# The router chain of a two-layer trunk: score shift on TensorE, sigmoid read from the banks, the last turned half copied by two engines, ties by one comparison

## The chip, the cores and the metric

The kernel runs on one core of one Trainium2 chip. The metric is the device time of one execution in microseconds (us), as the median of several runs. Five engines work side by side and meet through semaphores: TensorE (PE in the rows; PEld is its weight load), VectorE (DVE), ScalarE (ACT), GpSimd (POOL) and SyncE (SP), which here issues the large loads. Matmul results stand in eight PSUM banks of 512 f32 columns on each of 128 partitions.

## The reference, cut to what matters

The reference is a decoder trunk of two layers over 256 tokens of width 1024. Each layer has a mixer (attention, gating, convolution, output projection), a LayerNorm, and then a mixture of 16 experts, with a LayerNorm behind it. The change is in the router, between the first LayerNorm and the experts:

```python
h = layer_norm(DEEPNORM_ALPHA * h + mix, ln_mix_g[l], ln_mix_b[l])
scores = jax.nn.sigmoid((hf @ w_router).astype(jnp.float32))
biased = (scores + router_bias).reshape(n, N_EXPERT_GROUPS, EXPERTS_PER_GROUP)
grp_score = jnp.sum(lax.top_k(biased, TOP_K)[0], axis=-1)
grp = jnp.argmax(grp_score, axis=-1)
in_grp = jnp.take_along_axis(biased, grp[:, None, None], axis=1)[:, 0]
_, local = lax.top_k(in_grp, TOP_K)
```

So each token gets the best of four groups of four experts, and in it the best two experts; of equal values the earlier one wins. The gates are the two scores, divided by their sum. All expert weights (48 units of 2 MB for each layer) are streamed from HBM.

## The kernel before, in words

The 256 tokens are two tiles (b = 0, 1) of 128 tokens on the partitions. The order on each engine is written out by hand, one block for each engine; semaphores tie the blocks together. SyncE streams the weights, in units of 2 MB, into a ring of nine slots; it issues the load of a unit when PE has signalled that the unit nine before it is used up. In the expert stage PE takes one unit after the other (`gate_up`, L649; `down`, L670).

The stretch between the output projection (L515) and the first expert product runs like this in each layer. DVE adds the residual to each half tile and takes its statistics (`residual`, L1324 and L1327; `norm_variance`, L1245 and L1246); POOL makes the inverse deviation `rstd` (L1143). PE transposes the eight 128x128 chunks of each tile of h, not yet normalised (`turn`, L479); four chunks fill a bank. ACT copies three of the four half tiles to `xT` (L975) and DVE the fourth, the second half of tile 1 (L1272). PE multiplies each chunk with its slice of the router weights; four chunks lie side by side as strips of 32 partitions (L881). ACT copies the strips out (L981), and PE adds the four strips by a product with a 0/1 matrix (`fold`, L886).

Since h was not normalised, `router_scores` on DVE repairs the scores: with the mean, the bank and a row of sums of the weights (L1427), then with `rstd` and a row of shifts (L1430), for each tile. ACT takes the sigmoid of both tiles at once, with the sign turned (L1118). Then `routing` on DVE adds the bias (L1358), forms sums of pairs (L1383, L1388), and ranks: `against` compares each value with the three others of its four, greater (L1367) and equal (L1368); `earlier` keeps an equality only for an earlier one (L1373); `rank_sum` counts both parts (L1377). The same three steps run on the scores of the groups. L1399 writes the mask of chosen experts.

From the mask, PE counts for each expert how many earlier tokens chose it (five small bf16 products, L892 to L896), DVE makes slot numbers (L1406) and from them 0/1 matrices (`pick`, L1455), and PE gathers the tokens of the first pair of experts (L582, 16 products with the rounded part n_hi of the normalised rows and 16 with the rest, n_lo). n_hi comes from ACT (L995), n_lo from DVE (L1436). ACT moves the gathered tokens to SBUF (`xe`, L1018), and the first expert product starts.

While PE would wait in this stretch, `keep_clock` (L471) runs products of ones that nobody reads: 18 between the fold and the mask, and 6 between the counts and the gather.

Of the kernel before, what the change touches and what calls it, by code (L numbers as in the profile page):

```python
# [17 lines left out]
P = 128  # L18
# [44 lines left out]
KEEP_START, KEEP_ROUTER, KEEP_SLOTS, KEEP_TURN = 14, 18, 6, 12  # L63
# [8 lines left out]
TR_ACT, TR_DVE = TURNED + 3, TURNED + 1  # L72
# [22 lines left out]
def small_table(ln_in_g, ln_in_b, conv_w, conv_b, sg_b, ln_mix_g, ln_mix_b, w_router, router_bias, ln_ffn_g, ln_ffn_b):  # L95
# [9 lines left out]
    t[:, T_TIE:T_TIE + 16] = (np.arange(4)[None, :] < np.arange(4)[:, None]).reshape(-1)  # L105
# [48 lines left out]
def trunk(nc, x, units, small_cols, order_cols, ln_rows, branch_rows, sgw_cols, out):  # L154
    with ExitStack() as ctx:
# [190 lines left out]
        score_in = sem("score_in")  # L346
# [120 lines left out]
        def _(pe):  # L467
# [13 lines left out]

            def sum_strips():
# [261 lines left out]
            def layer(l):  # L744
# [129 lines left out]
                for b in range(TB):  # L874
                    pe.wait_ge(residual_ready, 2 * TB * l + TB + b + 1)
                    turn(h, b)
                for b in range(TB):
                    wait_xT(l, b)
                    for c in range(KC):
                        q = c % 4 * STRIP  # L880
# [44 lines left out]
        def _(act):  # L925
# [46 lines left out]
            def half_turned(l, b, half):  # L972

                act.wait_ge(tr_pe, 4 * (3 * l + 2) + 2 * b + half + 1)
                act.activation(xT[:, 4 * half:4 * half + 4, b * P:(b + 1) * P],  # L975
                               bank[2 * b + half][:, :].rearrange("p (c t) -> p c t", c=4), ACT.Copy).then_inc(tr_act, 1)
# [20 lines left out]
            def experts(l, ps, pairs, rnd, it):  # L997
# [24 lines left out]
                for j in range(pairs):  # L1022
# [20 lines left out]
                    if ps.main and j == 0:  # L1043
# [6 lines left out]
                           ACT.Copy).then_inc(shift_copied, 1)  # L1050
            for l in range(DEPTH):
# [165 lines left out]
        def _(dve):  # L1217
# [51 lines left out]
            def half_turned(l, b):  # L1269

                dve.wait_ge(tr_pe, 4 * (3 * l + 2) + 2 * b + 2)
                dve.tensor_copy(xT[:, 4:8, b * P:(b + 1) * P], bank[2 * b + 1][:, :].rearrange("p (c t) -> p c t", c=4))\  # L1272
                   .then_inc(tr_dve, 1)
# [78 lines left out]
            def routing(l):  # L1352
# [4 lines left out]
                dve.wait_ge(router_sig, l + 1)  # L1357
                step(dve.tensor_tensor(biased[:, :, :], score[:, :, :],  # L1358
                                       r_bias[:, :].unsqueeze(1).to_broadcast([P, TB, EXPERTS]), ALU.add))

                def against(v, n):

                    v = v.rearrange("p (g j) -> p g j", j=4)
                    them = v.unsqueeze(2).to_broadcast([P, n, 4, 4])
                    one = v.unsqueeze(3).to_broadcast([P, n, 4, 4])
                    over, equal = (cmp[:, i, 0:16 * n].rearrange("p (g i j) -> p g i j", i=4, j=4) for i in range(2))
# [3 lines left out]
                def earlier(n):  # L1370

                    equal = cmp[:, 1, 0:16 * n].rearrange("p (g i j) -> p g i j", i=4, j=4)
                    return dve.tensor_tensor(equal, equal, tie.unsqueeze(1).to_broadcast([P, n, 4, 4]), ALU.mult)  # L1373
# [6 lines left out]
                v = bi.rearrange("p (g j) -> p g j", j=PER_GROUP)  # L1380
# [317 lines left out]
```

## Time and profile before

| | us |
|---|---|
| median of three runs | 658.72 |
| lowest and highest run | 658.54, 659.53 |
| the profiled execution | 658.54 |
| its span in the trace | 656.7 |
| PE busy | 640.2 (97%) |
| DVE busy | 306.2 (47%) |
| ACT busy | 188.0 (29%) |
| DMA, mean over the span | 367 GB/s |

The span is the time from the first to the last instruction of the program in the trace; the execution takes 1.84 us more than it. A busy PE says little here, since the products of `keep_clock` count as busy too. The stretch described above takes from about 107 to 120.4 us in the first layer and from about 427 to 440.5 us in the second.

### The profile page before, as it was taken

To read this page: it belongs to the slowest core of one execution; us is meant where nothing else is said; L and a number is where in the kernel's file an instruction comes from. 1 tells how busy PE (TensorE), PEld (TensorE's weight loads), DVE (VectorE), ACT (ScalarE), POOL (GpSimd) and SP (SyncE) were. 2 spreads that over 40 slices of the span, in tenths; PEclk is the share of its full clock that TensorE was granted. 3 is DMA by queue.
4 is the path that set the end of the run, shared out by engine and by line. 5 is a ranking of instruction groups with operands and counts; after the bars stand their busy time and mean duration, and the time that the engine had idled before them with its cause. 6 is when DMAs were issued, how large, how long until landed. Compare 5 with 4: busy or idle time off the path is not lost.

```text
span 656.7 us, 7900 instructions
## 1 busy us (share of the span) xinstructions
PE 640.2 (97%) x3208; PEld 346.1 (53%) x3208; DVE 306.2 (47%) x598; ACT 188.0 (29%) x373; POOL 126.3 (19%) x118
## 2 busy tenths in 40 slices
PE   7999999999999999999999999999999999999994
PEld 5887786553333443333478888764433344333331
DVE  6598797821232220320548969884032140320326
ACT  3721863241110220101183277341310113100101
POOL 1997000700000000000069940024000000000001
PEclk9999999999999999999999999999999999999998
DMA  9991199899999999999997037988999999999991
GB/s 364 431 379 64 55 431 426 323 430 429 428 425 427 431 427 428 426 428 428 430 427 306 1 112 284 429 377 360 430 428 427 427 428 429 424 430 427 424 415 72
DMA packets 18330, 240.79 MB, mean 367 GB/s; under 512 B 2032, under 2 KB 2160, under 8 KB 3440
## 3 DMA queue, kind: packets, MB, share of 16 engines
q1 hardware_dynamic: 17136, 234.46, 84.6%
q10 hardware_dynamic: 1152, 5.77, 2.3%
q8 instruction: 27, 0.44, 0.3%
q14 instruction: 15, 0.12, 0.0%
HBM read 239.17 MB, written 1.05 MB: 366 GB/s over the span
## 4 chain that ended last, share of the span: by engine, by line
PE 82%; DVE 9%; DMA 5%; ACT 2%; issue 1%; POOL 0%; DVEq 0%
PE bank L649 31%; PE bank L670 16%; PE bank L541 12%; PE bank L698 5%; DMA ring<-in_units 5%; PE bank L762 4%; DVE w_split L1298 3%; PE bank L622 2%; PE bank L515 2%; PE bank L602 2%; PE bank L471 2%; PE bank L582 1%; PE bank L529 1%; PE bank L659 1%; DVE h L1338 1%
## 5 line engine op out<-in xcount | busy, mean ns | idle before, releaser
L649 PE MATMUL bank<-ring,xe 128*64 128x512 f32 x1024 | 223.6, 593 | 0.3 <-DMA ring<-in_units 0.3
L649 PEld LDWEIGHTS bank<-ring,xe 128*64 128x64 f32 x1024 | 74.4, 137 | 142.9 <-issue 140.1
L670 PE MATMUL bank<-ring,area_b 128*64 128x512 f32 x512 | 113.8, 596 | 0.2
L1497 DVE TENSOR_TENSOR area_b<-area_b,bank 128x512 f32<-128x512 f32 x16 | 11.0, 687 | 209.2 <-PE bank L649 209.2
L1143 POOL TENSOR_TENSOR rstd<-var_eps,half_neg 128x1 f32<-128x1 f32 x18 | 11.9, 665 | 490.5 <-DVE var_eps L1246 490.5
L1172 POOL TENSOR_TENSOR in_lo<-ring,in_hi 128x512 fp32r<-128x512 f32 x60 | 75.8, 1313 | 9.8 <-ACT in_hi L958 9.7
L670 PEld LDWEIGHTS bank<-ring,area_b 128*64 128x64 f32 x512 | 35.2, 137 | 66.7 <-issue 64.9
L1517 DVE SCALAR_TENSOR_TENSOR y_lo<-bank,slot_gate,y_hi 128x512 fp32r<-128x512 f32 x32 | 24.0, 751 | 85.0 <-ACT y_hi L1041 85.0
L1027 ACT ACTIVATE area_b<-bank 128x512 f32<-128x512 f32 x16 | 9.6, 597 | 163.4 <-PE bank L649 163.4
L1041 ACT ACTIVATE y_hi<-bank,slot_gate 128x512 fp32r<-128x512 f32 x32 | 22.0, 687 | 96.4 <-PE bank L670 96.4
L541 PE MATMUL bank<-in_hi,xi_hi 128*128 128x512 f32 x120 | 47.5, 396 | 0.0
L541 PE MATMUL bank<-in_lo,xi_hi 128*128 128x512 f32 x120 | 46.8, 390 | 0.0
L541 PE MATMUL bank<-in_hi,xi_lo 128*128 128x512 f32 x120 | 46.7, 389 | 0.0
L1571 DVE SCALAR_TENSOR_TENSOR bank<-mix,small,bank 128x256 f32<-128x256 f32 x116 | 45.6, 484 | 0.0
L958 ACT ACTIVATE in_hi<-ring 128x512 fp32r<-128x512 f32 x60 | 32.5, 628 | 36.1 <-PE bank L541 31.2
L515 PE MATMUL bank<-w_split,x_hi 128*128 128x512 f32 x128 | 39.9, 393 | 0.9 <-DVE w_split L1298 0.8
L1475 DVE TENSOR_TENSOR h<-h,bank 128x512 f32<-128x512 f32 x60 | 38.3, 680 | 1.7 <-PE bank L698 1.7
L1018 ACT ACTIVATE xe<-bank,small 128x128 f32<-128x128 f32 (+2 forms) x48 | 29.0, 639 | 33.7 <-PE bank L622 15.6
L698 PE MATMUL bank<-y_hi,back 128*128 128x512 f32 x64 | 29.2, 457 | 0.1
L762 PE MATMUL bank<-xT_area,ring 128*128 128x256 f32 x128 | 28.1, 380 | 0.7 <-ACT xT_area L936 0.7
L515 PEld LDWEIGHTS bank<-w_split,x_hi 128*128 128x128 f32 x128 | 23.7, 188 | 7.1 <-DVE w_split L1298 1.6
L762 PEld LDWEIGHTS bank<-xT_area,ring 128*128 128x128 f32 x128 | 24.2, 190 | 4.1 <-issue 0.9
(181 smaller groups left out, 737.6 us busy)
## 6 DMA issues: line engine op xcount, KB each, us to landing
ring<-in_units SPq DMA_DIRECT2D x109, 2048.0 KB, 23.2
ln_par<-in_ln_rows ACTq DMA_DIRECT2D x4, 1024.0 KB, 8.9
ring<-in_units SPq DMA_DIRECT2D x2, 1024.0 KB, 8.1
h<-in_x SPq DMA_DIRECT2D x2, 512.0 KB, 4.1
piece_area<-in_branch_rows ACTq DMA_DIRECT2D x2, 512.0 KB, 4.9
ln_par<-in_ln_rows SPq DMA_DIRECT2D x1, 1024.0 KB, 35.8
piece_area<-in_sgw_cols ACTq DMA_DIRECT2D x2, 256.0 KB, 5.1
out<-h SPq DMA_DIRECT2D x1, 512.0 KB, 2.7
```

The costliest lines, as they stand in the source:

```text
L515: mm = pe.matmul(bank[4 + 2 * b + n][:, :], x[:, k0, b * P:(b + 1) * P], w[:, part, :], start=k0 == 0 and k == 0, stop=k0 == KC - 1 and k ...
L541: mm = pe.matmul(dst[:, :], x[:, c, b * P:(b + 1) * P], w, start=c == 0 and k == 0, stop=c == KC - 1 and k == 2)
L649: mm = pe.matmul(bank[2 + m][e * SLOTS:(e + 1) * SLOTS, :], xe[:, k, at + e * SLOTS:at + (e + 1) * SLOTS], w[:, c, m, e, :], start=k == 0, ...
L670: mm = pe.matmul(bank[5 + n][e * SLOTS:(e + 1) * SLOTS, :], hidT[:, k, e * SLOTS:(e + 1) * SLOTS], w[:, k, e, :], start=k == 0, stop=k == ...
L698: mm = pe.matmul(bank[banks[k]][:, :], back[:, b, :], part[:, n * BANK:(n + 1) * BANK], start=part is y_hi and not rows_in_bank, stop=part ...
L762: mm = pe.matmul(bank[4 + k // 2][:, (k % 2) * SEQ:(k % 2 + 1) * SEQ], w[:, 1 - k // 2, c, (k % 2) * P:(k % 2 + 1) * P], xT[:, c, :], star ...
L958: act.activation(in_hi[i][:, :], unit_at(n)[:, i % KC * BANK:(i % KC + 1) * BANK], ACT.Copy)\
L1018: act.activation(xe[:, c, at], src, ACT.Identity, scale=col_par[:, 2 * l + 1, 0, c:c + 1], bias=col_par[:, 2 * l + 1, 1, c:c + 1])\
L1172: pool.tensor_tensor(in_lo[at][:, cols], ring[:, at, cols], in_hi[i][:, :].bitcast(F32), ALU.subtract).then_inc(in_lo_ready, 1)
L1475: dve.tensor_tensor(a, a, bank[COMB_BANKS[k]][:, :], ALU.add).then_inc(s["added"], 1)
L1517: dve.scalar_tensor_tensor(out=y_lo[:, half], in0=bank[5 + n][:, :], scalar=slot_gate[:, j % 2:j % 2 + 1], in1=y_hi[:, half].bitcast(F32), ...
L1571: ins = dve.scalar_tensor_tensor(out=(conv if k == TAPS - 1 else sums)[:, cb, :], in0=src, scalar=tap, in1=sums[:, cb, :], op0=ALU.mult, o ...
```

## The change

The diff does five things. Line numbers of the changed kernel are other ones than those before.

- The mean and shift of the router scores no longer come after the fold on DVE. `router_shift` makes them ahead, from mean, variance and `rstd` (two DVE instructions for each tile), and PE adds them into the bank by a product with the identity, ahead of the fold, which adds onto it.
- ACT reads the bank itself, with `rstd` as the scale of the sigmoid, one instruction for each tile. `router_scores` is gone.
- The last turned half (second half of tile 1) goes in two parts: ACT copies chunks 4 and 5, DVE chunks 6 and 7, which PE turns into another bank (7). PE waits for them chunk by chunk.
- The comparison is one subtraction and one comparison of the difference with a table (0, or -2e-38 where an earlier one wins ties), in place of greater, equal and a product; the count runs over half as many elements.
- The slot numbers of both tiles are one instruction, and so is the first `pick`. `keep_clock` runs 12 and 4 products in place of 18 and 6.

```diff
-KEEP_START, KEEP_ROUTER, KEEP_SLOTS, KEEP_TURN = 14, 18, 6, 12
+KEEP_START, KEEP_ROUTER, KEEP_SLOTS, KEEP_TURN = 14, 12, 4, 12
...
+            def turn_last(src, b):
+                for c in range(KC):
+                    dst = bank[LAST_TURN_BANK if c >= 6 else 2 * b + c // 4]
+                    mm = pe.transpose(dst[:, c % 4 * P:(c % 4 + 1) * P], src[:, b, c * P:(c + 1) * P], ident)
+                    if c in (3, 5):
+                        mm.then_inc(tr_pe, 1)
+                mm.then_inc(last_turned, 1)
...
-            def wait_xT(l, b):
-                pe.wait_ge(tr_act, TR_ACT * l + TURNED + 2 + b)
-                if b == TB - 1:
+            def wait_xT(l, b, c):
+                if b == 0 and c == 0:
+                    pe.wait_ge(tr_act, TR_ACT * l + TURNED + 2)
+                elif b == 1 and c == 0:
+                    pe.wait_ge(tr_act, TR_ACT * l + TURNED + 3)
+                elif b == 1 and c == 4:
+                    pe.wait_ge(tr_act, TR_ACT * l + TURNED + 4)
+                elif b == 1 and c == 6:
                     pe.wait_ge(tr_dve, TR_DVE * (l + 1))
...
                 for b in range(TB):
+                    pe.wait_ge(score_shift, TB * l + b + 1)
+                    pe.matmul(bank[SCORE_BANKS[b]][:, 64:64 + EXPERTS], ident, slot[:, b, :], start=True, stop=False)
                     pe.wait_ge(strips_copied, TB * l + b + 1)
-                    pe.matmul(bank[(5, 4)[b]][:, 64:64 + EXPERTS], part_logits[:, b, :], fold,
-                              start=True, stop=True).then_inc(router_pe, 1)
+                    pe.matmul(bank[SCORE_BANKS[b]][:, 64:64 + EXPERTS], part_logits[:, b, :], fold,
+                              start=False, stop=True).then_inc(router_pe, 1)
                 keep_clock(2, KEEP_ROUTER)
...
                 half_turned(l, 1, 0)
+                half_turned(l, 1, 1)
                 strips_out(l, 0)
                 strips_out(l, 1)
-                act.wait_ge(score_in, TB * (l + 1))
-                act.activation(score[:, :, :], rt_e[:, :, :], ACT.Sigmoid, scale=-1.0).then_inc(router_sig, 1)
+                for b in range(TB):
+                    i = TB + l * LN_TILES + 2 * TB + b
+                    act.wait_ge(router_pe, TB * l + b + 1)
+                    act.activation(score[:, b, :], bank[SCORE_BANKS[b]][:, 64:64 + EXPERTS], ACT.Sigmoid,
+                                   scale=rstd[:, i:i + 1]).then_inc(router_sig, 1)
...
-                    dve.tensor_tensor(over, them, one, ALU.is_gt)
-                    return dve.tensor_tensor(equal, them, one, ALU.is_equal)
...
+                    return dve.tensor_tensor(beaten(n), v.unsqueeze(2).to_broadcast([P, n, 4, 4]),
+                                             v.unsqueeze(3).to_broadcast([P, n, 4, 4]), ALU.subtract)
+                def with_ties(n):
+                    return dve.tensor_tensor(beaten(n), beaten(n), tie.unsqueeze(1).to_broadcast([P, n, 4, 4]), ALU.is_gt)
                 def rank_sum(dst, n):
-                    return dve.tensor_reduce(dst, cmp[:, :, 0:16 * n].rearrange("p i (x j) -> p x i j", j=4), AX_XY, ALU.add)
+                    return dve.tensor_reduce(dst, cmp[:, 0, 0:16 * n].rearrange("p (x j) -> p x j", j=4), AX_X, ALU.add)
...
-            def router_scores(l, b, i):
...
+            def router_shift(l, b, i):
+                dve.wait_ge(ln_rstd, i + 1)
+                step(dve.tensor_scalar(gate[:, b, :], router_rows[:, l, 1, :], var_eps[:, i:i + 1], rstd[:, i:i + 1],
+                                       ALU.mult, ALU.mult))
+                dve.scalar_tensor_tensor(out=slot[:, b, :], in0=router_rows[:, l, 0, :], scalar=mv[:, b, 0:1],
+                                         in1=gate[:, b, :], op0=ALU.mult, op1=ALU.subtract).then_inc(score_shift, 1)
...
+                    if ps.main and g == 0 and e0 == 0:
+                        nums = slot[:, :, e0:e1]
+                        dve.tensor_tensor(pick[:, :, 0:n * SLOTS].rearrange("p b (e s) -> p b e s", s=SLOTS),
...
                 norm_center(i0, h[:, 0, :], 0)
+                router_shift(l, 0, i0)
                 step(residual(l, 1, 1))
                 i1 = norm_variance(1, 2)
                 half_turned(l, 1)
+                router_shift(l, 1, i1)
                 norm_center(i1, h[:, 1, :], 1)
-                router_scores(l, 0, i0)
-                router_scores(l, 1, i1)
                 routing(l)
```

On DVE, from the residual of tile 1's second half (`h<-h,bank`) to the bias of the router, the order before was this:

```order
L1324 SCALAR_TENSOR_TENSOR h<-h,bank 128x512 [waits chunk_used]
L1327 BN_STATS stats<-h 128x6 [waits residual_ready]
L1245 BN_AGGR mv<-stats 128x2 [waits dve_step]
L1246 TENSOR_SCALAR var_eps<-mv 128x1 [waits dve_step]
L1272 COPY xT_area<-bank 128x4x128 [waits tr_pe]
L1260 TENSOR_SCALAR mix<-h,mv,rstd 128x1024 [waits ln_rstd]
L1427 SCALAR_TENSOR_TENSOR area_b<-router_rows,mv,bank 128x16 [waits router_pe,shift_copied]
L1430 SCALAR_TENSOR_TENSOR area_b<-area_b,rstd,router_rows 128x16 [waits dve_step]
L1427 SCALAR_TENSOR_TENSOR area_b<-router_rows,mv,bank 128x16 [waits router_pe]
L1430 SCALAR_TENSOR_TENSOR area_b<-area_b,rstd,router_rows 128x16 [waits dve_step]
L1358 TENSOR_TENSOR area_b<-area_b,small 128x32 [waits router_sig]
```

The same place on DVE now, where `gate` and `slot` serve as room for the shift:

```order
L1450 TENSOR_SCALAR gate<-router_rows,var_eps,rstd 128x16 [waits ln_rstd,shift_copied]
L1452 SCALAR_TENSOR_TENSOR slot<-router_rows,mv,gate 128x16 [waits dve_step]
L1349 SCALAR_TENSOR_TENSOR h<-h,bank 128x512 [waits chunk_used]
L1352 BN_STATS stats<-h 128x6 [waits residual_ready]
L1270 BN_AGGR mv<-stats 128x2 [waits dve_step]
L1271 TENSOR_SCALAR var_eps<-mv 128x1 [waits dve_step]
L1297 COPY xT_area<-bank 128x2x128 [waits last_turned]
L1450 TENSOR_SCALAR gate<-router_rows,var_eps,rstd 128x16 [waits ln_rstd]
L1452 SCALAR_TENSOR_TENSOR slot<-router_rows,mv,gate 128x16 [waits dve_step]
L1285 TENSOR_SCALAR mix<-h,mv,rstd 128x1024 [waits ln_rstd]
L1383 TENSOR_TENSOR area_b<-area_b,small 128x32 [waits router_sig]
```

The four instructions that stood behind the fold (waits router_pe) are gone; four that wait for `rstd` alone stand ahead of it, two of them ahead of the residual of tile 1.

On PE, from the router products of tile 1 (`xT_area,small 32x128`) to the counts (`mask_row`), the order before was this:

```order
L881 MATMUL bank<-xT_area,small 32x128 [waits tr_dve,tr_act]
L881 MATMUL bank<-xT_area,small 32x128 x7
L886 MATMUL bank<-small,area_a 128x16 [waits strips_copied] x2
L471 MATMUL bank<-ones_bf 128x512 x18
L892 MATMUL bank<-mask_row,before_bf 128x16 [waits casts,mask_ready]
```

The same place on PE now, with the shift as `slot,small` (small holds the identity):

```order
L899 MATMUL bank<-xT_area,small 32x128 [waits tr_act]
L899 MATMUL bank<-xT_area,small 32x128 x3
L899 MATMUL bank<-xT_area,small 32x128 [waits tr_act]
L899 MATMUL bank<-xT_area,small 32x128
L899 MATMUL bank<-xT_area,small 32x128 [waits tr_dve]
L899 MATMUL bank<-xT_area,small 32x128
L904 MATMUL bank<-slot,small 128x16 [waits score_shift]
L906 MATMUL bank<-small,area_a 128x16 [waits strips_copied]
L904 MATMUL bank<-slot,small 128x16 [waits score_shift]
L906 MATMUL bank<-small,area_a 128x16 [waits strips_copied]
L475 MATMUL bank<-ones_bf 128x512 x12
L912 MATMUL bank<-mask_row,before_bf 128x16 [waits casts,mask_ready]
```

One wait for the whole of tile 1 has become three, and two products with the identity stand between the strips and the folds.

## Rows read from the trace of the kernel before

**Rows 1.** Chain of waits, first layer's router: start us, length us, what.

```profile
109.17 0.70 DVE xT_area L1272
...
110.00 0.68 PE bank L881 x16
...
110.70 0.29 ACT area_a L981
...
111.03 0.40 PE bank L886 x2
111.43 3.89 PE bank L471 x18
...
116.91 3.52 PE bank L582 x32
```

**Rows 2.** Chain of waits near the end of the program.

```profile
598.74 30.85 DMA ring<-in_units
```

**Rows 3.** Stretches: busy us by engine, granted TensorE clock, DMA share, GB/s.

```profile
120.00:128.00 8.00, 8.00 (x40) 3.46 (x41) 7.86 (x8) 3.98 (x9) 7.84 (x4) 1.00 0.59 206
440.00:448.00 8.00, 8.00 (x41) 3.56 (x42) 7.86 (x8) 4.09 (x9) 7.84 (x4) 1.00 0.54 180
```

**Rows 4.** PE's timeline: start us, length us, instruction, count, idle time before.

```profile
107.09 2.03 PE L479 MATMUL bank<-small,h 128*128 128x128 f32 x16
109.06 0.64 PE L881 MATMUL bank<-xT_area,small 128*32 128x128 f32 x16
...
110.58 0.85 PE L886 MATMUL bank<-small,area_a 128*128 128x16 f32 x4
...
115.46 1.46 PE L471 MATMUL bank<-ones_bf 128*128 128x512 bf16 x6
```

**Rows 5.** ACT in the first router.

```profile
107.73 1.60 ACT L975 ACTIVATE xT_area<-bank 128x512 f32<-128x512 f32 x3 [7.34 <-PE bank L479]
109.77 0.28 ACT L981 ACTIVATE area_a<-bank 128x128 f32<-128x128 f32 x1 [0.44 <-PE bank L881]
...
112.04 0.23 ACT L1118 ACTIVATE area_b<-area_b 128x32 f32<-128x32 f32 x1 [1.06 <-DVE area_b L1430]
```

**Rows 6.** Groups of one shape on ACT: count, busy us, mean ns, idle before.

```profile
L1018 ACT ACTIVATE xe<-bank,small 128x128 f32<-128x128 f32 x16 | 5.8, 467 | 11.3 <-PE bank L582 11.3
```

**Rows 7.** DVE in the first router.

```profile
112.30 0.19 DVE L1358 TENSOR_TENSOR area_b<-area_b,small 128x32 f32<-128x32 f32 x1 [0.30 <-ACT area_b L1118]
...
112.80 0.29 DVE L1367 TENSOR_TENSOR area_b<-area_b 128x128 f32<-128x128 f32 x1
113.00 0.28 DVE L1368 TENSOR_TENSOR area_b<-area_b 128x128 f32<-128x128 f32 x1
...
113.32 0.29 DVE L1373 TENSOR_TENSOR area_b<-area_b,small 128x128 f32<-128x128 f32 x1
113.65 0.42 DVE L1377 TENSOR_REDUCE area_b<-area_b 128x32 f32<-128x256 f32 x1
114.17 0.19 DVE L1367 TENSOR_TENSOR area_b<-gsum 128x32 f32<-128x32 f32 x1
114.28 0.18 DVE L1368 TENSOR_TENSOR area_b<-gsum 128x32 f32<-128x32 f32 x1
...
114.82 0.22 DVE L1377 TENSOR_REDUCE gsum<-area_b 128x8 f32<-128x64 f32 x1
115.07 0.19 DVE L1399 SCALAR_TENSOR_TENSOR mask_row<-gsum,area_b 128x32 bf16<-128x32 f32 x1
115.72 0.26 DVE L1406 SCALAR_TENSOR_TENSOR slot<-bank,mask_row 128x16 f32<-128x16 f32 x2 [0.45 <-PE bank L896]
116.01 0.50 DVE L1455 TENSOR_TENSOR pick<-small,slot 128x128 fp32r<-128x128 f32 x2
```

**Rows 8.** Stretches around PE's last products; columns as in Rows 3.

```profile
646.97:652.40 5.43, 0.46 (x2) 0.02 (x1) 5.26 (x9) 1.19 (x2) 1.84 (x2) 1.00 0.03 8
652.40:656.70 4.30, 0.00 (x0) 0.00 (x0) 1.78 (x3) 0.00 (x0) 0.00 (x0) 0.50 0.63 244
```

More of the change, by code:

```diff
@@ L71 @@
 TURNED = 4 * TB
-TR_ACT, TR_DVE = TURNED + 3, TURNED + 1
+TR_ACT, TR_DVE = TURNED + 4, TURNED + 1
+LAST_TURN_BANK = 7
+SCORE_BANKS = (5, 0)
+TIE = -2e-38
 T_WRT = 0
@@ L104, in small_table @@
     t[:, T_IOTA:T_IOTA + SLOTS] = 1 + np.arange(SLOTS)
-    t[:, T_TIE:T_TIE + 16] = (np.arange(4)[None, :] < np.arange(4)[:, None]).reshape(-1)
+    t[:, T_TIE:T_TIE + 16] = np.where(np.arange(4)[None, :] < np.arange(4)[:, None], TIE, 0.0).reshape(-1)
     r = np.arange(P)
@@ L974, in half_turned @@
                 act.wait_ge(tr_pe, 4 * (3 * l + 2) + 2 * b + half + 1)
-                act.activation(xT[:, 4 * half:4 * half + 4, b * P:(b + 1) * P],
-                               bank[2 * b + half][:, :].rearrange("p (c t) -> p c t", c=4), ACT.Copy).then_inc(tr_act, 1)
+                n = 2 if b == 1 and half == 1 else 4
+                act.activation(xT[:, 4 * half:4 * half + n, b * P:(b + 1) * P],
+                               bank[2 * b + half][:, 0:n * P].rearrange("p (c t) -> p c t", c=n), ACT.Copy).then_inc(tr_act, 1)
             def strips_out(l, b):
@@ L1049, in _ @@
             act.activation(strip_sums[:, :, :], bank[5][:, 0:2 * DEPTH].rearrange("p (l i) -> p l i", l=DEPTH),
-                           ACT.Copy).then_inc(shift_copied, 1)
+                           ACT.Copy, scale=-1.0).then_inc(shift_copied, 1)
             for l in range(DEPTH):
@@ L1355, in routing, with beaten @@
                 ra = rank[:, :, :].rearrange("p b e -> p (b e)")
[L1357 removed]
+                dve.wait_ge(router_sig, TB * (l + 1))
                 step(dve.tensor_tensor(biased[:, :, :], score[:, :, :],
                                        r_bias[:, :].unsqueeze(1).to_broadcast([P, TB, EXPERTS]), ALU.add))
+                def beaten(n):
+                    return cmp[:, 0, 0:16 * n].rearrange("p (g i j) -> p g i j", i=4, j=4)
                 def against(v, n):
                     v = v.rearrange("p (g j) -> p g j", j=4)
[L1364 to L1373 removed]
+                    return dve.tensor_tensor(beaten(n), v.unsqueeze(2).to_broadcast([P, n, 4, 4]),
+                                             v.unsqueeze(3).to_broadcast([P, n, 4, 4]), ALU.subtract)
+                def with_ties(n):
+                    return dve.tensor_tensor(beaten(n), beaten(n), tie.unsqueeze(1).to_broadcast([P, n, 4, 4]), ALU.is_gt)
                 def rank_sum(dst, n):
[L1377 removed]
+                    return dve.tensor_reduce(dst, cmp[:, 0, 0:16 * n].rearrange("p (x j) -> p x j", j=4), AX_X, ALU.add)
                 groups = TB * EGROUPS
                 v = bi.rearrange("p (g j) -> p g j", j=PER_GROUP)
+                compared = mark(against(bi, groups))
                 at = 0
@@ L1385, in routing @@
                     at += PER_GROUP - d
-                compared = mark(against(bi, groups))
+                dve.wait_ge(dve_step, compared)
+                tied = mark(with_ties(groups))
                 dve.wait_ge(dve_step, two_summed)
                 group_scored = mark(dve.tensor_reduce(gsum[:, 0, :], two_sums[:, :, :], AX_X, ALU.max))
-                dve.wait_ge(dve_step, compared)
-                step(earlier(groups))
+                dve.wait_ge(dve_step, tied)
                 ranked = mark(rank_sum(ra, groups))
@@ L1394, in routing @@
                 step(against(gsum[:, 0, :], TB))
-                mark(earlier(TB))
+                mark(with_ties(TB))
                 step(dve.tensor_scalar(se, ra, 2.0, None, ALU.is_lt))
@@ L1404, in routing @@
                 dve.wait_ge(before_pe, l + 1)
-                for b in range(TB):
-                    ins = dve.scalar_tensor_tensor(out=slot[:, b, :], in0=bank[5][:, b * 16:(b + 1) * 16], scalar=1.0,
-                                                   in1=mask_row[:, b, :], op0=ALU.add, op1=ALU.mult)
-                step(ins)
+                step(dve.scalar_tensor_tensor(out=slot[:, :, :], in0=bank[5][:, 0:2 * EXPERTS].rearrange("p (b e) -> p b e", b=TB),
+                                              scalar=1.0, in1=mask_row[:, :, :], op0=ALU.add, op1=ALU.mult))
             def gates(l):
```

28 lines of the change are left out of this document (13 added, 15 removed).

## The prediction, made before the changed kernel ran

> **What bounds the kernel now.** I began with the chain of waits over the whole program and looked for the stretch that the diff touches. In the first layer the chain passes from a DVE copy through the router products, an ACT copy and the fold into 18 unread products and on to the gather, L582 [rows 1]; the second layer repeats it link for link. So every link from the last turned half to the gather sets the end, and what follows, the expert stage, starts when the gather is through. Two things in that chain need care. It follows PE's own queue where PE was busy, so the 18 products (3.89 us, 0.216 each) stand where the real releaser is DVE: the mask ends at 115.07 + 0.19 = 115.26 [rows 7], when these products are all but over (111.43 + 3.89 = 115.32). Here both end together, so both must get shorter. Behind the counts it is different: six unread products from 115.46 at 0.216 hold PE until 116.75 [rows 4], while the first pick begins at 116.01 and both are done at 116.51 [rows 7]. There PE's filler ends last.
>
> Then I asked whether time won here reaches the end. Late in the second layer the chain holds a link of 30.85 us on the weight stream [rows 2]: PE has caught up with the loads. A faster router would then be worth nothing, unless the stream too starts earlier. The stretches around the first expert products show that it does: DMA is busy 0.59 and 0.54 of 8 us [rows 3], so it stands still for 8 x 0.41 = 3.28 us and 8 x 0.46 = 3.68 us, with its nine slots full, until PE frees the first. An earlier first product frees it earlier, and up to those 3.28 us stream and PE move together.
>
> **The change, step by step (first layer; the second repeats it).**
>
> *Last turned half.* PE's transposes end at 107.09 + 2.03 = 109.12 [rows 4], before and after. DVE then copied 512 columns in 0.69; tile 1's products began at 110.00, 0.13 behind its end [rows 1, 4]. Now DVE copies 256 columns. The trace has no such plain copy of a bank; its bounds are 0.29 (a DVE instruction of 128 columns [rows 7]) and 0.69. Half of 512 at the slope between these two gives 0.42, which I take: done at 109.60. ACT's part is bounded by 0.28 (128 columns) and 1.60 / 3 = 0.53 (512 columns) [rows 5]; linear between, 0.36. ACT's third copy ends at 107.73 + 1.60 = 109.33, so the fourth ends near 109.67. Chunks 0 to 3 of tile 1 need only the third copy and follow tile 0's products (from 109.06, 0.64 long) at once; chunks 4 to 7 start near 109.80. All eight took 0.64 from first start to last end; for four I take 0.44, since most of it is the length of the last one. So the strips are ready near 110.24 instead of 110.64. Won: 0.40. ACT's copy of tile 0's strips (109.77) has its input no earlier than before, and ACT is free by then.
>
> *Shift on PE.* Two products with the identity are added, of 128 weight columns and 16 moving ones. A fold is the same shape: two passes, 0.40 from its start to its end when it stands alone [rows 1]. Back to back, passes with 128 weight columns cost less: 32 take 3.52 us in the gather, 0.11 each [rows 1]. The bounds for one product are 0 (hidden while PE waits for ACT) and 0.40; I take 0.22. Four products, eight passes: the first starts 0.06 before the strips end, as the fold did (110.58 [rows 4]), at 110.18; the last pass starts at 110.18 + 7 x 0.11 = 110.95 and, with the 0.29 of one pass on top (0.40 less 0.11), ends at 111.24. ACT's copy of tile 1's strips, done at 110.24 + 0.06 + 0.28 = 110.58, is then not late; PE is. Before, the fold ended at 111.03 + 0.40 = 111.43. Won so far: 0.19.
>
> The four new DVE instructions are hidden. Each is about as long as the smallest DVE rows, 0.19 [rows 7], a pair with the wait between them some 0.5. The first pair runs behind tile 0's normalisation, where DVE waits for the last products of the projection; without that wait it would cost its 0.5 on the path. The second pair needs POOL's `rstd` and the half copy (109.60), so it ends near 110.2; the identity product of tile 1 stands behind four passes, at 110.18 + 4 x 0.11 = 110.62, and would be late only if `rstd` came after 110.1. Tile 1's normalisation moves behind this pair; ACT needs it only after the sigmoids, near 111.5, and DVE has nothing else until then.
>
> *Sigmoid.* Between fold and bias stood the repair of both tiles on DVE and one sigmoid: 112.30 - 111.43 = 0.87 [rows 1, 7]. Now ACT reads the bank as soon as the fold is done. A plain ACT copy of 128 columns costs 0.28 [rows 5], one with two per-partition operands 0.47 [rows 6], so each operand adds about 0.09; the sigmoid with one of them and only 16 columns lies between 0.23 (the old one, from SBUF [rows 5]) and 0.37. I take 0.27. Tile 0's sigmoid is over by then. With 0.07 for the two hand-overs (what lies between the end of the old sigmoid, 112.04 + 0.23, and the bias is 0.03; the other I take as 0.04) the bias begins at 111.24 + 0.27 + 0.07 = 111.58. Won so far: 0.72.
>
> *Ties.* Before, the product with the tie table began 1.02 after the bias (113.32) and the count of 256 elements took 0.42 [rows 7]. The first comparison began 0.50 after it, and the second 0.20 later. Now one of these, the subtraction, is left (ahead of the pair sums, which moves nothing), so the tie comparison begins at 0.70: 0.32 won. The count runs over 128 elements; between 0.42 for 256 and 0.22 for 64, 0.29: 0.13 won. In the round of the groups one comparison goes (114.28 - 114.17 = 0.11) and the count has 32 elements, 0.03 less. Sum 0.59. The mask begins at 115.07 - 0.72 - 0.59 = 113.76. PE's 12 products start near 111.06 and end at 111.06 + 12 x 0.216 = 113.65: the mask is now the later one, by some 0.3 us with its own length. What covered the chain is gone, but nothing is delayed.
>
> *Slots and pick.* From mask to slot 0.65 as before: 114.41. One instruction for both tiles in place of two (0.29 from slot to pick before) gives, with 0.19 and a hand-over of 0.04, the pick at 114.64. The joint pick has 256 columns; bounds are one old pick, 0.29, and two, 0.58; 0.42, near their middle. Done at 115.06, and PE sees it near 115.12. Four unread products begin 0.39 behind the mask's start as before, at 114.15, and end at 115.01, so the pick decides. Before, PE was free for the gather at 116.75. **Won: 1.63 us a layer.** The gather's second half waits for n_lo, which DVE begins right after the pick in both kernels, under the gather's first half (16 x 0.11 = 1.76 us), so that distance stays.
>
> Two layers: 3.26 us. The profiled execution took 658.54 (span 656.7 and 1.84 around it), which gives 655.28. The median of the runs shown lies 0.18 above that execution, so I say 655.4; the times below are again against 658.54.
>
> **The clock.** In the last stretches of the trace the granted clock is 1.00 up to 652.40, although PE's last product ended near 647, and 0.50 after that [rows 8]: full clock is 2.4 GHz, the half is 1.2. The gaps that the change opens, about 0.3 us before the counts and 0.1 before the gather, come after a stretch of real and unread products, so by these rows the clock stays. The Trainium skill, in "TensorE: Matmul & The Clock Gate", section "Why this matters for your kernels", warns of idle gaps between bursts of products, since they cost the full clock. [...]
>
> **Rivals.**
> 1. *The clock falls (slower).* PE has fewer products between the projection and the gather, the clock drops to half, and the gather runs at 1.2 GHz. Its 3.52 us would be 7.04: 3.52 lost against 1.63 won, for each layer +1.89, in all 662.3. It decides from 1.63 us of loss a layer, about half a gather. Against it: rows 8. Chance 0.05.
> 2. *The weight stream keeps the end (no change).* If the first unit is freed no earlier, PE meets the same loads at the same times: 658.5. For it: the link in rows 2. Against it: the idle 3.28 and 3.68 us of rows 3, about twice the gain. Chance 0.08.
> 3. *The shift on PE does not do what it says.* If each of the four products costs the 0.40 of a lone fold, the last ends at 110.18 + 1.60 = 111.78, later than before; 0.54 of the gain goes: 1.09 a layer, 656.4. For it: PE switches from strips to full width there. Chance 0.15.
>
> The forecast itself has 0.72.
>
> **How the numbers follow.** Low end of the forecast: identity products hidden (0.21 more, then ACT's copy of the strips is late), sigmoid at 0.23 (0.04), pick at 0.29 (0.13 at most, then the filler holds PE): 2.0 a layer, 654.5. High end: rival 3 and a pick of 0.58 (0.16): 0.93 a layer, 656.7. I give 654.2 to 657.1, which leaves out rivals 1 and 2 and a little of either end. A measurement of this kernel can tell about 0.2% (1.3 us) from no change, so faster means under 657.4: 0.87; the same 0.08; slower 0.05.
>
> **What would show it.** After the change: tile 1's router products beginning right behind tile 0's; the bias of the router 0.7 to 0.8 us nearer to the last transpose; 2.18 us from bias to mask in place of 2.77; gather starting 1.6 to 1.7 us earlier, released by the pick; DMA's standstill shorter by as much in both layers; granted clock 1.00. I am wrong if the folds end later than 111.4, if the clock in the gather is under 1.00, or if the gather moves and the end of the expert stage does not.

## The result and the profile after

The changed kernel takes 655.43 us (median of five runs, 655.29 to 656.8); the kernel before took 658.72 (five runs, 658.32 to 659.63). The ratio is 0.9949 with an interval of 0.9932 to 0.9966. The profiled execution took 655.3 us, its span 653.5 against 656.7. The forecast was 655.4 us. A ratio here carries its own interval and is not the quotient of the two medians.

Profiled executions differ by up to 3.3 us in their first 20 us (in half_by_dve, below, the granted clock was 0.50 from 10.0 to 16.8 us, and the last projection product began at 110.07), so stages are counted here from the start of the last projection product, the last work on PE ahead of the transposes: 106.86 us before, 106.78 after (layer 2: 427.01 and 425.44). All values are of layer 1; those of layer 2 lie within 0.05 of them. The two starts, before and after, and the gather's first row before:

```profile
106.86 0.40 PE L515 MATMUL bank<-w_split,x_lo 128*128 128x512 f32 x1
...
106.78 0.40 PE L533 MATMUL bank<-w_split,x_lo 128*128 128x512 f32 x1
...
116.56 2.09 PE L582 MATMUL bank<-pick,n_hi 128*128 128x128 f32 x16
```

| us from the last projection product | before | after | won | forecast |
|---|---|---|---|---|
| strips of tile 1 ready | 3.79 | 3.28 | 0.51 | 0.40 |
| last fold ends | 4.57 | 4.28 | 0.29 | 0.19 |
| bias begins | 5.44 | 4.62 | 0.82 | 0.72 |
| mask begins | 8.21 | 6.79 | 1.42 | 1.31 |
| gather's first product | 9.70 | 8.25 | 1.45 | |
| its second product | 9.95 | 8.39 | 1.56 | |
| gather ends | 13.58 | 12.01 | 1.57 | 1.63 |

The gather's first product is the poorer measure of the two: before, it started beside the end of the last filler, 0.25 ahead of the second product, where it is now 0.14. From the last projection product of layer 1 to that of layer 2 it is 320.15 us before and 318.67 after, and from there to the end 229.72 and 228.04: 1.48 and 1.68 won, and 0.08 by the earlier start (which is none of the change's doing), in sum 3.24.

The chain of waits of the changed kernel in the first router (start us, length us, what) answers to [rows 1]:

```profile
109.05 1.01 PE bank L899 x32
110.06 0.32 PE bank L904 x2
110.38 0.22 PE bank L906 x2
110.60 0.22 PE bank L904 x2
...
111.09 0.28 ACT area_b L1142
...
111.40 0.20 DVE area_b L1383
...
112.74 0.02 DVEq L1419
...
112.80 0.20 DVE area_b L1393
...
113.57 0.20 DVE mask_row L1425
...
113.81 0.18 PE bank L912
...
114.10 0.88 PE bank L475 x4
...
115.02 3.76 PE bank L600 x32
```

The 18 unread products are out of the chain: from fold to mask it now runs through ACT (the sigmoid, L1142) and DVE, and the mask (L1425) releases the counts (L912). All 32 passes of the strips stand in one unbroken piece; tile 1's had started behind a DVE copy. The DVEq row is a wait that stands alone on DVE's queue (L1419, ahead of the second ranking). Ahead of the gather (L600) the chain again follows PE's own queue, into four unread products.

DVE's timeline of the changed kernel (start, length, instruction, in brackets the idle time before it) answers to [rows 7]:

```profile
109.08 0.42 DVE L1297 COPY xT_area<-bank 128x256 f32<-128x256 f32 x1
109.73 0.29 DVE L1450 TENSOR_SCALAR gate<-router_rows,var_eps,rstd 128x16 f32<-128x16 f32 x1 [0.22 <-POOL rstd L1168]
110.06 0.23 DVE L1452 SCALAR_TENSOR_TENSOR slot<-router_rows,mv,gate 128x16 f32<-128x16 f32 x1
...
111.40 0.19 DVE L1383 TENSOR_TENSOR area_b<-area_b,small 128x32 f32<-128x32 f32 x1 [0.38 <-ACT area_b L1142]
...
112.41 0.29 DVE L1402 TENSOR_REDUCE area_b<-area_b 128x32 f32<-128x128 f32 x1
...
113.57 0.19 DVE L1425 SCALAR_TENSOR_TENSOR mask_row<-gsum,area_b 128x32 bf16<-128x32 f32 x1
114.20 0.19 DVE L1431 SCALAR_TENSOR_TENSOR slot<-bank,mask_row 128x32 f32<-128x32 f32 x1 [0.45 <-PE bank L916]
114.50 0.42 DVE L1477 TENSOR_TENSOR pick<-small,slot 128x256 fp32r<-128x256 f32 x1
```

From bias to mask it is 113.57 - 111.40 = 2.17 us, where it was 2.77. The joint pick ends at 114.92. And on PE and ACT:

```profile
113.81 0.18 PE L912 MATMUL bank<-mask_row,before_bf 128*128 128x16 bf16 x1 [0.16 <-DVE mask_row L1425]
113.95 1.02 PE L475 MATMUL bank<-ones_bf 128*128 128x512 bf16 x4
115.02 1.97 PE L600 MATMUL bank<-pick,n_hi 128*128 128x128 f32 x16
```

```profile
111.09 0.28 ACT L1142 ACTIVATE area_b<-bank,rstd 128x16 f32<-128x16 f32 x1 [0.17 <-PE bank L906]
```

Four unread products at 0.216 from 113.95 hold PE until 114.81; the 1.02 of the row goes to the modelled end of the last one. The gather begins at 115.02, 0.10 behind the pick's end, so the pick releases it, and the chain's row of fillers names what runs beside the reason, as it did before the change.

The stretches around the first expert products (busy us by engine, granted clock, DMA share, GB/s), against [rows 3]:

```profile
115.00:119.00 4.00, 3.98 (x34) 3.87 (x36) 4.00 (x4) 0.85 (x3) 1.73 (x1) 1.00 0.98 418
120.00:128.00 8.00, 8.00 (x40) 3.28 (x38) 7.38 (x8) 2.34 (x5) 7.84 (x4) 1.00 0.77 290
440.00:448.00 8.00, 8.00 (x40) 3.28 (x38) 6.04 (x6) 1.01 (x1) 7.76 (x5) 1.00 0.76 285
```

The clock in the gather is full. DMA stands still for 8 x 0.23 = 1.84 and 8 x 0.24 = 1.92 us, where it was 3.28 and 3.68. SyncE's loads of weight units begin again earlier, after and before in layer 1:

```profile
122.44 10.63 SPq L440 DMA_DIRECT2D ring<-in_units  x4
...
124.09 10.63 SPq L436 DMA_DIRECT2D ring<-in_units  x4
```

That is 1.65 us earlier; in layer 2 it is 3.09 (441.10 in place of 444.19), both layers' gains together, and the end of the program moves with them.

### The profile page after: what moved, and what is told of

Its sections match the earlier page's. It is cut to its first block, busy times and chain, and to the rows that moved or that the text cites. A ratio compares the mean times of both kernels' runs of the same rounds, so it can differ in the third digit from the quotient of the medians.

```text
span 653.5 us, 7880 instructions
## 1 busy us (share of the span) xinstructions
PE 638.5 (98%) x3200; PEld 345.5 (53%) x3200; DVE 302.0 (46%) x590; ACT 189.3 (29%) x377; POOL 126.4 (19%) x118
## 4 chain that ended last, share of the span: by engine, by line
PE 77%; DMA 10%; DVE 9%; ACT 2%; issue 1%; POOL 0%; DVEq 0%
PE bank L667 28%; PE bank L688 15%; PE bank L559 12%; DMA ring<-in_units 9%; PE bank L716 5%; PE bank L780 4%; DVE w_split L1323 3%; PE bank L640 2%; PE bank L533 2%; PE bank L620 2%; PE bank L600 1%; PE bank L547 1%; PE bank L677 1%; DVE h L1363 1%; DVE h L1361 1%
```

## The experiments

Each is the changed kernel with one thing undone, left out or altered; before_short_filler alone starts from the kernel before. "Moved" means against the same stage of the changed kernel. "Beside it" is the kernel before, timed together with the run; "the layers" are the two stretches from one last projection product to the next and to the end. Runs timed once are read by their stages and not by their time.

**old_filler18_6.** Is the shorter filler needed, or is the chain's gain there without it?

```diff
-KEEP_START, KEEP_ROUTER, KEEP_SLOTS, KEEP_TURN = 14, 12, 4, 12
+KEEP_START, KEEP_ROUTER, KEEP_SLOTS, KEEP_TURN = 14, 18, 6, 12
```

> The changed kernel with the unread products back at 18 and 6. My theory: the chain and the filler both had to get shorter. The 18 products start at 110.90 and hold PE until 110.90 + 18 x 0.216 = 114.79, so the counts start there instead of 113.81; with six more behind them PE is free for the gather at 116.22 instead of 115.02. 1.2 us a layer lost, 2.4 in all: about 657.8, and nearly all of it reaches the end, since the weight stream starts later by as much. Rival (the filler never counted, PE's queue only seemed to end last): counts at 113.81 and 655.4 as in the changed kernel. Rival (the weight stream has its own pace): the gather moves by 1.2 a layer, the end by less than 0.5 in all.

658.07 us against 659.23 beside it, ratio 0.9978 (0.9960 to 0.9996). PE's timeline:

```profile
114.15 4.04 PE L475 MATMUL bank<-ones_bf 128*128 128x512 bf16 x18
118.03 0.17 PE L912 MATMUL bank<-mask_row,before_bf 128*128 128x16 bf16 x1
```

The counts have no idle time before them: the 18 products hold PE, and the counts come 0.97 later, the gather's second product 1.10 (1.2 expected). The layers are longer by 0.94 and 1.34. So 2.3 of the 3.24 us are there only because the filler was cut with the chain, and a loss ahead of the gather reaches the end.

**before_short_filler.** The opposite corner: the old chain with the short filler.

```diff
-KEEP_START, KEEP_ROUTER, KEEP_SLOTS, KEEP_TURN = 14, 18, 6, 12
+KEEP_START, KEEP_ROUTER, KEEP_SLOTS, KEEP_TURN = 14, 12, 4, 12
```

> The kernel before with only the unread products cut to 12 and 4. My theory: the mask, not the 18 products, released the counts (115.32 stays, with PE idle from 113.87), but the six held the gather: with four it starts at about 116.40 (the first pick ends at 116.30) in place of 116.70. 0.3 a layer, 0.6 in all: 658.1. Rival (PE's queue held both, as the chain of waits draws it): counts earlier by up to 1.3 us, 656 or less.

659.33 against 659.23, ratio 0.9988 (0.9972 to 1.0004).

```profile
115.25 0.18 PE L892 MATMUL bank<-mask_row,before_bf 128*128 128x16 bf16 x1 [1.29 <-DVE mask_row L1399]
```

PE now waits 1.29 us for the mask, but the counts do not move; behind them the gather's second product comes 0.27 earlier, by the two products fewer, and the layers are shorter by 0.27 and 0.25 (0.3 expected). The rival, by which the filler was the chain, falls: DVE set the mask, and the filler was just long enough to hide it.

**no_filler.** The forecast said that the clock stays, whatever PE idles here.

```diff
-KEEP_START, KEEP_ROUTER, KEEP_SLOTS, KEEP_TURN = 14, 12, 4, 12
+KEEP_START, KEEP_ROUTER, KEEP_SLOTS, KEEP_TURN = 14, 0, 0, 12
```

> The changed kernel with no unread products in the router at all (0 and 0). My theory: the granted clock stays at 1.00, since the trace before kept it through a stretch in which PE had almost nothing to do; then nothing on the chain moves (the mask and the pick decide), counts at 113.8, gather at 115.0, 655.4. Rival (the clock falls in the pauses of 2.7 and 0.9 us): a granted clock below 1.00 between 111 and 125 us, the gather's 32 products take up to 7.0 us in place of 3.5, first expert products at 1.19 in place of 0.593 each, and 2 x 3.5 us or more: 662 or later.

667.01 against 659.23, ratio 1.0097 (1.0068 to 1.0126). Up to the pick nothing moved (mask at 6.79, pick over at 8.14), but the gather ends at 14.92 and 15.32 in place of 12.01 and 12.00. PE's timeline and three stretches:

```profile
116.92 0.18 PE L912 MATMUL bank<-mask_row,before_bf 128*128 128x16 bf16 x1 [2.76 <-DVE mask_row L1425]
...
118.14 3.26 PE L600 MATMUL bank<-pick,n_hi 128*128 128x128 f32 x16 [0.93 <-issue]
```

```profile
113.00:118.14 5.14, 1.45 (x22) 1.19 (x14) 3.93 (x19) 2.80 (x6) 0.00 (x0) 1.00 1.01 424
118.14:124.81 6.67, 6.67 (x34) 6.55 (x36) 6.67 (x6) 1.25 (x4) 4.35 (x2) 0.53 0.96 407
124.81:132.00 7.19, 7.19 (x26) 2.21 (x28) 5.70 (x6) 2.94 (x6) 6.95 (x5) 0.72 0.22 48
```

After pauses of 2.76 and 0.93 us the granted clock is 0.53 in the gather, and it is still below full in the stretch after it. In this layer it had been 1.00 through both pauses (the first of the three stretches) and fell inside the gather. The layers are 5.0 and 5.4 us longer, more than the 2.9 and 3.3 of the gather. My theory falls: the first rival's mechanism exists, and it is the short filler that keeps it off.

**filler_0_4 and filler_12_0.** Which of the two pauses does it? One run each, 659.8 before.

```diff
-KEEP_START, KEEP_ROUTER, KEEP_SLOTS, KEEP_TURN = 14, 12, 4, 12
+KEEP_START, KEEP_ROUTER, KEEP_SLOTS, KEEP_TURN = 14, 0, 4, 12   # filler_0_4
+KEEP_START, KEEP_ROUTER, KEEP_SLOTS, KEEP_TURN = 14, 12, 0, 12  # filler_12_0
```

> The changed kernel with no unread products ahead of the counts and four behind them. With none at all the clock fell in the gather. Theory A (the long pause ahead of the counts, 2.8 us, is what costs the clock): it falls again, granted clock 0.50 in the gather and the gather 6.7 us long. Theory B (the products right ahead of the gather hold it): granted clock 1.00 in the gather, 3.76 us.

> The changed kernel with twelve unread products ahead of the counts and none behind them, a pause of 0.9 us ahead of the gather. Theory A (the long pause ahead of the counts is what costs the clock): granted clock 1.00, the gather as in the changed kernel, 3.76 us long and released at the same time by the pick. Theory B: the clock falls in the gather, which takes up to 6.7 us.

filler_0_4 took 667.95 us. Stretches of layer 1, from within the pause ahead of the counts to the gather's end:

```profile
112.40:115.10 2.70, 0.00 (x0) 0.00 (x1) 2.12 (x13) 2.14 (x3) 0.00 (x0) 0.84 0.95 401
115.10:116.56 1.46, 1.46 (x9) 0.63 (x10) 0.94 (x3) 0.00 (x0) 0.00 (x0) 0.50 1.07 449
116.56:123.85 7.29, 7.29 (x36) 7.08 (x36) 7.29 (x6) 1.25 (x4) 5.19 (x3) 0.50 0.86 365
```

The clock fell while PE stood still, and four unread products did not bring it back before the gather; the layers are 5.8 and 5.6 us longer. filler_12_0 took 659.8; the gather of layer 1, and that of layer 2:

```profile
116.37:122.15 5.78, 5.78 (x34) 5.66 (x36) 5.78 (x6) 1.24 (x4) 3.45 (x2) 0.62 1.00 428
438.26:442.02 3.76, 3.76 (x34) 3.68 (x35) 3.76 (x4) 0.63 (x2) 1.51 (x1) 1.00 0.99 423
```

The same instructions behind the same pause of 0.93 us had a mean clock of 0.62 in one layer and 1.00 in the other, and only the first layer is longer, by 3.2 us. So the pause ahead of the counts suffices alone (in both layers of this one run); the one ahead of the gather cost the clock in one layer of two. Neither theory foresaw that, and what the two layers of filler_12_0 had different is open.

**half_by_dve.** How much of the strips' gain is the split copy, how much the wait chunk by chunk? DVE copies the whole half, PE keeps its own waits.

```diff
...
-                dve.wait_ge(last_turned, l + 1)
-                dve.tensor_copy(xT[:, 6:8, b * P:(b + 1) * P],
+                dve.wait_ge(tr_pe, 4 * (3 * l + 2) + 2 * b + 2)
+                dve.tensor_copy(xT[:, 4:8, b * P:(b + 1) * P],
...
```

The lines left out drop ACT's copy of chunks 4 and 5, turn the whole half into one bank again, and let PE wait for DVE at chunk 4.

> The changed kernel with the last turned half copied by DVE alone (512 columns, 0.69 us), but PE still waiting chunk by chunk. My theory: chunks 0 to 3 of tile 1 run at once as now; chunks 4 to 7 wait until 109.08 + 0.69 + 0.14 = 109.92, the strips end near 110.35 in place of 110.06, and since PE is busy from there to the last fold everything up to the gather comes 0.29 later: 0.6 in all, 656.0. Rival (the chunk-wise waits alone make the gain): strips at 110.06 and 655.4. Rival (the copy by two engines is the whole gain of that step): 0.5 a layer, 656.4.

656.62 against 659.23, ratio 0.9947 (0.9926 to 0.9969).

The strips here, and below them those of the changed kernel:

```profile
112.27 1.28 PE L897 MATMUL bank<-xT_area,small 128*32 128x128 f32 x32
...
108.97 1.08 PE L899 MATMUL bank<-xT_area,small 128*32 128x128 f32 x32
```

They take 1.28 us in place of 1.08, and everything behind moved by 0.20 up to the gather's end (0.29 expected); the layers are longer by 0.22 and 0.27. Of 0.51 us won by the strips, 0.20 is the copy and the other 0.31 is what the finer waits give without it. The timed ratio alone cannot tell this from the changed kernel.

**no_shift.** What do the identity products cost on the path? One run.

```diff
-                    pe.matmul(bank[SCORE_BANKS[b]][:, 64:64 + EXPERTS], ident, slot[:, b, :], start=True, stop=False)
...
-                              start=False, stop=True).then_inc(router_pe, 1)
+                              start=True, stop=True).then_inc(router_pe, 1)
```

> The changed kernel without the two identity products on PE, so the mean and shift are missing from the router scores (the DVE instructions that make them stay); the tokens go to somewhat other experts. My theory: PE is busy from the first transpose to the last fold, so the four passes cost on the path what they take until ACT's copy of the strips is the later one: the last fold ends 0.22 earlier (from the last projection product 4.06 in place of 4.28), the gather too. Rival (they are hidden under ACT's copy of the strips): 4.28 stays. Rival 3 of the prediction (a lone fold's 0.40 each): 0.8 earlier, or to ACT's limit.

656.28 against 659.8 beside it. The chain:

```profile
110.44 1.01 PE bank L899 x32
...
111.50 0.37 PE bank L905 x2
...
111.94 0.38 PE bank L905 x2
```

Without the shift both folds stand alone, each with a gap ahead of it: 0.87 us from the strips to the end of the folds. With the shift there are eight passes without a gap in 111.06 - 110.06 = 1.00. The last fold ends 0.14 earlier without it (0.22 expected), and the gather too. But this run is not quite the changed kernel less the shift: both of PE's waits ahead of each fold are left, and one of them now stands alone on its queue. ACT's copy of tile 1's strips, and that wait (L904):

```profile
111.52 0.28 ACT L1001 ACTIVATE area_a<-bank 128x128 f32<-128x128 f32 x1 [0.16 <-PE bank L899]
...
L904 PEldq EVENT_SEMAPHORE  x4: 51/51/51, 111.4 to 430.4; - x4
```

The second fold begins 0.14 behind the end of ACT's copy (111.80), where it was 0.04 in the kernel before [rows 1]. So the shift costs 0.14 us a layer against this run, and some 0.1 more against folds without that wait, which was not run by itself. For that price the stretch from the last fold to the bias falls from 0.87 to 0.34 us.

**old_ties.** The old comparison (greater, equal, product, and the count over both parts); one run.

```diff
-                    return dve.tensor_tensor(beaten(n), v.unsqueeze(2).to_broadcast([P, n, 4, 4]),
-                                             v.unsqueeze(3).to_broadcast([P, n, 4, 4]), ALU.subtract)
+                    dve.tensor_tensor(over, them, one, ALU.is_gt)
+                    return dve.tensor_tensor(equal, them, one, ALU.is_equal)
...
-                    return dve.tensor_tensor(beaten(n), beaten(n), tie.unsqueeze(1).to_broadcast([P, n, 4, 4]), ALU.is_gt)
+                    return dve.tensor_tensor(equal, equal, tie.unsqueeze(1).to_broadcast([P, n, 4, 4]), ALU.mult)
```

> The changed kernel with the comparison of before (greater, equal, product with a 0/1 table, count over twice as many elements). My theory: in the round of the experts the equal adds 0.20 and the longer count 0.13, in the round of the groups 0.11 and 0.03: from bias to mask 2.66 in place of 2.17, and the gather 0.49 later in each layer, 1.0 in all. Rival (the DVE comparisons lie beside PE's unread products): no later gather.

656.59 against 659.8 beside it.

```profile
111.63 0.19 DVE L1383 TENSOR_TENSOR area_b<-area_b,small 128x32 f32<-128x32 f32 x1 [0.38 <-ACT area_b L1142]
...
112.84 0.42 DVE L1402 TENSOR_REDUCE area_b<-area_b 128x32 f32<-128x256 f32 x1
...
114.27 0.19 DVE L1425 SCALAR_TENSOR_TENSOR mask_row<-gsum,area_b 128x32 bf16<-128x32 f32 x1
```

From bias to mask it is 2.64 us, 0.47 more than in the changed kernel (0.49 expected), and the gather ends 0.47 later; the layers are longer by 0.31 and 0.84 (1.0 expected in all). The count over 256 elements takes 0.42 again in place of 0.29.

**two_picks.** The joint pick ended 0.10 before the gather. Was joining it a gain? Here the first pick is two instructions again, one for each tile.

```diff
-                    if ps.main and g == 0 and e0 == 0:
-                        nums = slot[:, :, e0:e1]
-                        dve.tensor_tensor(pick[:, :, 0:n * SLOTS].rearrange("p b (e s) -> p b e s", s=SLOTS),
...
-                        return
```

> The changed kernel with the first pick in two instructions again, one for each tile. In the changed kernel a wait stands by itself ahead of the joint pick, 0.10 from slot to pick where it was 0.03 before, and PE gets both tiles only at its end. Theory: the first of two picks starts 0.06 earlier and ends 0.20 earlier (7.95 after the last projection product, in place of 8.15), the second pick and n_lo are not late, so the gather starts near 8.05 to 8.2 in place of 8.39, 0.2 a layer, 0.4 in all. Rival (the gather's second half then waits for n_lo, which DVE starts no earlier): the start moves and the end of the gather, 12.01, stays.

655.4 us (654.83 to 658.28) against 659.84, ratio 0.9938 (0.9921 to 0.9956).

```profile
114.42 0.19 DVE L1431 SCALAR_TENSOR_TENSOR slot<-bank,mask_row 128x32 f32<-128x32 f32 x1 [0.45 <-PE bank L916]
114.64 0.49 DVE L1477 TENSOR_TENSOR pick<-small,slot 128x128 fp32r<-128x128 f32 x2
```

The pick begins 0.22 behind the slots in place of 0.30, and tile 0's part, all that the gather's first product reads, is over 0.20 earlier; the gather's second product and its end come 0.20 earlier, and the layers are shorter by 0.24 each. PE has no idle time left there: the last filler starts 0.22 us before the gather, its own pace, so filler and pick now end together.

**two_picks_fewer_waits.** The same, one filler less (3), and without two waits of DVE that an earlier wait already covers.

```diff
-KEEP_START, KEEP_ROUTER, KEEP_SLOTS, KEEP_TURN = 14, 12, 4, 12
+KEEP_START, KEEP_ROUTER, KEEP_SLOTS, KEEP_TURN = 14, 12, 3, 12
...
-                dve.wait_ge(dve_step, group_scored)
...
-                    dve.wait_ge(mask_ready, l + 1)
```

> As the run with two picks, and also without two waits that others already imply (for the groups' maximum ahead of the groups' comparison, and for the mask ahead of the slots), and three unread products in place of four ahead of the gather, so that they don't hold it. Theory: each of the two waits costs 0.07 on the path, so the gather starts 0.34 earlier than in the changed kernel, about 0.7 in all: near 0.1% under the changed kernel, which only the trace can tell. Rival (the waits overlap with what the instruction waits for anyway): as with two picks.

655.7 us (654.56 to 657.98) against 659.84, ratio 0.9946 (0.9925 to 0.9967).

```profile
114.17 0.19 DVE L1428 SCALAR_TENSOR_TENSOR slot<-bank,mask_row 128x32 f32<-128x32 f32 x1 [0.38 <-PE bank L916]
114.40 0.49 DVE L1474 TENSOR_TENSOR pick<-small,slot 128x128 fp32r<-128x128 f32 x2
```

The mask is 0.06 earlier, the slots follow it 0.07 sooner, and the gather ends at 11.68, 0.33 before that of the changed kernel. Layer 2 is shorter by 0.29 us; layer 1 by 0.01 only, and why it is not passed on there was not found. Neither version can be told from the changed kernel by its time: both intervals contain 0.9949.

## Why the prediction was right

**The chain.** Up to the mask every stage came out a tenth better than forecast, all of it won at the strips, which gave 0.51 in place of 0.40; the steps from there to the mask came out within 0.01. Behind the mask some 0.16 of the forecast was missing (below). The copies were as computed, DVE's 0.42 and ACT's 0.38 (0.36 forecast); what I had not seen is that PE now runs all 32 passes without a break, in 1.01 us. The forecast began chunks 4 to 7 only at 109.80 and gave them 0.44, as if they were a group of their own. By half_by_dve 0.31 of the 0.51 is there with the finer waits alone.

**The shift.** Eight passes from 110.06 to 111.06 are 0.125 each, near the 0.11 taken from the gather. From the strips to the end of the last fold it is 1.00 in place of 0.78: 0.22 lost, where the forecast had 0.21. no_shift gives only 0.14, because its second fold comes late for ACT's copy by some 0.1, as shown there; that the wait left alone is the reason fits its rows but was not tested. The third rival (0.40 each) is refuted. The new DVE pair of tile 1 ended at 110.29, against 110.2 forecast, and its product came without a gap.

**Sigmoid and ties.** The sigmoid took 0.28 (0.27 forecast), and the bias came 0.34 behind the fold, exactly as forecast. Ties won 0.60 where 0.59 was forecast; old_ties gives back 0.47 of it; the other 0.13 must lie in the order and the waits of the steps around the comparison, which old_ties leaves as changed, and was not taken apart. Reading the banks by ACT was not undone in a run of its own; its 0.53 is the difference of the rows from fold to bias (0.87 and 0.34).

**Slots and pick.** This is the step that was mis-sized. Between mask and slots nothing changed, as forecast; the pick began 0.30 behind the slots (0.23 forecast), because a wait stands alone on DVE's queue ahead of it (L1253):

```profile
L1253 DVEq EVENT_SEMAPHORE  x2: 21/21/21, 114.4 to 433.1; - x2
```

two_picks has no such wait there. From the mask's start to the gather's release the forecast had 1.36 us (113.76 to 115.12), and it was 1.45 (113.57 to 115.02): 0.09 too little. Another 0.07 lies in what it was set against: the forecast counted from the end of the old filler, 116.75, but the gather before had begun beside it, at 116.56, and took 3.69 from 116.75 to its end, where it now takes 3.76. So the 1.63 of the forecast became 1.57. The forecast also priced the joint pick only against the old pair, and never asked which part the gather's first product needs. By two_picks the join is a loss of 0.20 us a layer; the sum could miss it, because before the change the filler, not the pick, had set the gather.

**The stream.** The second rival (the stream keeps the end) is refuted by the shorter standstill, by the earlier loads and by old_filler18_6, whose 1.10 a layer came back at the end.

**The clock.** The forecast was right here for a wrong reason. [Rows 8] show full clock with almost no work on PE, and from that I let the clock stay over gaps of 0.3 and 0.1 us, and in the expectation of no_filler over pauses of 2.7 and 0.9. no_filler and filler_0_4 show it fall in or behind a pause of 2.76 us and cost 2.9 to 3.8 us in the gather of each layer, near the 3.52 that the first rival was given. What it cost behind the gather the rival left out: the layers were 5.0 to 5.8 us longer. The Trainium skill, "TensorE: Matmul & The Clock Gate", section "Why this matters for your kernels", warns of idle gaps between bursts of matmuls, and these two runs agree that such a gap costs the full clock; their pauses are shorter than the gaps that its row names, and there the measurement decides. In all six profiled runs with 12 and 4 products the clock was 1.00 in the router and the gather of both layers, in before_short_filler with 1.29 us of pause ahead of the counts too. So the first rival did not come true here, but the argument against it does not hold: rows 8 are the end of the program and say nothing of a pause followed by a gather.

The errors partly cancel: in each layer 0.11 too little up to the mask, some 0.16 too much behind it. That the spans give 3.24 against the 3.26 of the forecast is luck to that extent, and 0.08 of the 3.24 is the earlier start, which no step of the forecast makes.

## What to carry to other kernels

Filler products that hold the clock have to be cut when the chain beside them gets shorter, or they become the chain: uncut they would have kept 2.3 of 3.2 us here. Here they could not be cut to nothing either: without them the clock fell. Measure the clock in the next long group of products, not in the pause (in layer 1 of no_filler it was still 1.00 there). Before two instructions are joined to save a fixed cost, ask whether the first reader needs only one half.

## What the runs showed that I had not expected

In filler_0_4 the granted clock fell to 0.50 within a pause of PE of 2.76 us and stayed there through 1.46 us of counts and unread products and through a gather of 7.29 us; in filler_12_0, behind 0.93 us of pause, it fell in one layer of an execution and not in the other. A wait that stands alone on DVE's queue costs a little by itself: between the end of the slots and the start of the pick lie 0.11 us with it (114.20 + 0.19 to 114.50) and 0.03 without (114.42 + 0.19 to 114.64), and each wait taken out in two_picks_fewer_waits won 0.06 to 0.07. And a matter of reading: in both kernels the chain of waits shows the unread products where another engine is the reason; the idle time of the next product and the pace of the filler decide it.
